# A decoder block on one core: norm scales made by one matmul with a constant matrix, squares summed on GpSimd at one place, and one step of the FFN moved

## The chip, the cores and the metric

The kernel runs on one core of a Trainium2 chip. A core has five engines with queues of their own: TensorE (PE; its weight loads are PEld), VectorE (DVE), ScalarE (ACT), GpSimd (POOL) and SyncE (SP, which issues DMAs here). They run at the same time and wait for each other by semaphores. The metric is the time of one execution in microseconds (us), as the median of several runs.

## The reference, cut to what matters

```python
def rmsnorm(x, g, eps=1e-6):
    return x * lax.rsqrt(jnp.mean(x * x, axis=-1, keepdims=True) + eps) * g

mod = silu(c) @ w_ada + b_ada                      # nine sections of 1024: shift, scale, gate, three times
h = rmsnorm(x, g_ffn1) * (1 + sc1) + sh1
x = x + 0.5 * gt1 * ((silu(h @ w1) * (h @ w3)) @ w2)      # FFN 1: 1024 -> 2816 -> 1024
h = rmsnorm(x, g_mix) * (1 + sc2) + sh2
x = x + gt2 * mixer(h)                             # attention, short convolution, output projection
h = rmsnorm(x, g_ffn2) * (1 + sc3) + sh3
x = x + 0.5 * gt3 * ((silu(h @ v1) * (h @ v3)) @ v2)      # FFN 2
return rmsnorm(x, g_final) * (1 + scf) + shf
```

x has 1024 tokens of 1024 values, all in fp32. There are four norms over all 1024 values of a token.

## The kernel before

**Layout.** X is kept in SBUF with the features across the 128 partitions (eight chunks k of 128) and the tokens along the free axis, in two halves of 512. So the mean of a norm runs over the partitions, and a norm is made in eight pieces q = 0 to 7, two halves of tokens for each of the four norms: q=0, 1 at the start, 2 and 3 at the end of the first FFN, 4 and 5 at the mixer's end, 6 and 7 at the end.

**How a norm is made.** ScalarE squares the chunks of a half (`square`), VectorE adds them into `SqSum` (`add_squares`, semaphore `ssum`; at the start in a loop of its own). TensorE then takes four fp32 matmuls with `Mean`, a column of 1/1024 (`mean`), which leave the means of 512 tokens as 128x4 in PSUM bank 6. ScalarE takes the root of that (`root`), VectorE the reciprocal, and copies each of the four columns over 128 columns (`spread`), and TensorE turns this back by four matmuls with the identity into a 128x512 tile of PSUM in which each partition holds the scale of every token (`bcast`, bank 7 or 6). The products with X (`nm` in an FFN's beginning, `norm_mul` elsewhere) read that bank.

**Precision.** A large product is three matmuls in a rounded form of fp32: operands are split into a high half, made on ScalarE (`prep_hi`, `t_hi`, `Bh`, `Wh`), and a low half, made on VectorE (`prep_lo`, `t_lo`, `Bl`, `Wl`).

**An FFN's up part.** The hidden units come in 22 pairs of groups; the first two are made plainly (192 matmuls, eight tiles), all others by a scheme of Strassen's kind with seven tiles instead of eight, 148 tiles in all. Its right-hand operands are sums of blocks of the modulated X; `t_add` and `t_lo` on VectorE and `t_hi` on ScalarE make them for tile kinds j = 1, 2, 4 and 6, once for each FFN, while the plain group runs. The one for j = 6 is called T4 here; the first tile that reads it is tile 14. The weights' halves are made AHEAD = 5 tiles before they are used. In the loop over t (from 8) stand: the weights of tile t+5, the eviction of tile t-1, every third step a sum of down weights, and a tile of the ada product for a later section (`ada_tile`, 128x1024; the first of them at t=9), whose weights GpSimd's queue loads 512 KB at a time into two buffers, `Ada`. SyncE's queue loads the up weights `Raw`, 512 KB each; a load into a buffer waits for the low half of the tile that read it last (`w_lo`).

**An FFN's down part** has seven passes of eleven tiles. In the last pass the norm of the first half of tokens is made between the tiles (`BEHIND`), and in the first FFN the mixer's first product follows.

**The mixer's end** is sixteen tiles t of the output projection (eight for each half), which VectorE adds into X (`add_out`, L1241), ScalarE squares and VectorE sums, with the means of q=4 and 5.

**Order.** No scheduler is at work: each engine's order is written out in its own block, and each waits for the others by semaphores with fixed counts. What stands behind a waiting instruction on the same engine waits with it.

Of the kernel before, what the change touches and what calls it, by code (L numbers as in the profile page):

```python
# [149 lines left out]
def program(nc, up_w, down_w, units, ada, x_t, cols_d, lam_d, rope_d, square_d, out_t):  # L150
    ctx = ExitStack()
    with ctx:
# [87 lines left out]
        Mean, _ = place("Mean", [P, 1])  # L240
# [684 lines left out]
        def _(dve):  # L925
# [121 lines left out]
            def up(ph):  # L1047
                if ph:
                    nm(ph, 0)
                    nm(ph, 1)  # L1050
# [65 lines left out]
            def down(ph):  # L1116
                q = 2 + 4 * ph
                for m in range(N_DOWN):
# [836 lines left out]
```

## Time and profile before

| | |
|---|---|
| median of 3 runs | 1944.05 us (1943.22 to 1945.5) |
| the profiled execution | 1939.83 us, span 1938.0 us |
| busy, share of the span | PE 95%, PEld 76%, DVE 66%, ACT 40%, POOL 14% |
| mean granted clock of TensorE | 0.984 |
| busiest group | L1435, matmuls 128x512: 442.9, 441.8 and 441.0 us for 1120 each |

The span is the time from the first to the last instruction; the profiled execution lies a little outside the three timed runs, which are separate executions. A granted clock of 1 is the full speed. Busy shares are averages over stages; matmuls of 512 columns overlap one another, so that a matmul's own length is more than the step from one to the next.

### The profile page before, as it was taken

The numbers are of one execution on the slowest core, as the hardware profiler recorded it, in microseconds if no ns is written. First come the engines' busy times: TensorE is split into PE (matmuls) and PEld (weight loads), VectorE is DVE, ScalarE is ACT, GpSimd is POOL, SyncE is SP. The second block draws the span as 40 slices with busy tenths as digits, with TensorE's granted clock in tenths as the row PEclk, the third lists the DMA queues.
The fourth block names the chain that finished last, engine by engine and source line by source line (L and its number), as shares of the span: only waits on it lengthen the run. The fifth ranks groups of instructions, "written<-read, shape, count | busy, mean of one in ns | idle before, by whom it ended". The sixth has DMA issues, their size and how long they took to land.

```text
span 1938.0 us, 22948 instructions
## 1 busy us (share of the span) xinstructions
PE 1839.6 (95%) x8248; PEld 1471.9 (76%) x8248; DVE 1283.6 (66%) x1978; ACT 782.2 (40%) x1401; POOL 263.8 (14%) x404
## 2 busy tenths in 40 slices
PE   5999999999999999999998897799999999999997
PEld 2778888888788877788866665577888888878885
DVE  5787777777576785535145767787666766567677
ACT  4733333333344563111135455574333333334445
POOL 2021211211220000000312330002111111122000
PEclk9999999999999999999999999999999999999998
DMA  8165565664774320111211100316445454487432
GB/s 310 55 223 212 190 222 189 214 205 167 270 216 145 99 99 33 33 55 33 87 44 28 38 23 1 130 55 201 169 169 178 169 196 152 150 272 214 136 96 89
DMA packets 99984, 269.76 MB, mean 139 GB/s; under 512 B 13088, under 2 KB 13472, under 8 KB 99744
## 3 DMA queue, kind: packets, MB, share of 16 engines
q1 hardware_dynamic: 62064, 146.30, 22.2%
q0 software_dynamic: 34304, 117.46, 17.9%
q10 hardware_dynamic: 3504, 4.53, 1.0%
q8 instruction: 66, 1.08, 0.2%
q14 instruction: 46, 0.38, 0.1%
HBM read 209.53 MB, written 54.53 MB: 136 GB/s over the span
## 4 chain that ended last, share of the span: by engine, by line
PE 83%; DVE 9%; ACT 3%; issue 2%; DMA 1%; POOL 1%; ACTq 1%; SPq 0%; DVEq 0%; POOLq 0%
PE PS L1435 59%; PE PS L1431 23%; DVE X L1241 1%; DVE NMax L1341 1%; ACTq L805 1%; PE PS L1838 1%; DMA TmpA<-TmpA 1%; DVE SqSum L1210 1%; POOL TmpA L526 0%; DVE TmpA L1228 0%; POOL NextQ L529 0%; DVE Ml L1164 0%; DMA X<-x_t 0%; DVE Wl L972 0%; DVE PR L1355 0%
## 5 line engine op out<-in xcount | busy, mean ns | idle before, releaser
L1435 PE MATMUL PS<-Bh,Wh 128*128 128x512 f32 x1120 | 442.9, 395 | 5.5 <-ACT T L604 5.5
L1435 PE MATMUL PS<-Bl,Wh 128*128 128x512 f32 x1120 | 441.8, 394 | 0.0
L1435 PE MATMUL PS<-Bh,Wl 128*128 128x512 f32 x1120 | 441.0, 394 | 0.0
L1435 PEld LDWEIGHTS PS<-Bh,Wh 128*128 128x128 f32 x1120 | 210.6, 188 | 57.5 <-DVE Wl L937 6.3
L1435 PEld LDWEIGHTS PS<-Bh,Wl 128*128 128x128 f32 x1120 | 210.5, 188 | 50.0
L1435 PEld LDWEIGHTS PS<-Bl,Wh 128*128 128x128 f32 x1120 | 210.7, 188 | 49.4
L1435 PE MATMUL PS<-Wh 128*128 128x512 f32 x616 | 240.3, 390 | 3.4 <-DVE Wl L972 1.7
L1435 PE MATMUL PS<-Wh,Wl 128*128 128x512 f32 x616 | 239.7, 389 | 0.0
L1435 PE MATMUL PS<-Wl,Wh 128*128 128x512 f32 x616 | 239.7, 389 | 0.0
L969 DVE TENSOR_TENSOR Wl<-RawB,Wh 128x512 fp32r<-128x512 f32 x154 | 106.6, 692 | 136.4 <-ACT Wh L579 135.3
L579 ACT ACTIVATE Wh<-RawB 128x512 fp32r<-128x512 f32 x154 | 97.5, 633 | 229.8 <-PE PS L1435 229.8
L604 ACT ACTIVATE T<-PS 128x512 f32<-128x512 f32 x120 | 71.8, 598 | 265.8 <-PE PS L1435 265.8
L937 DVE TENSOR_TENSOR Wl<-Sums,Wh 128x512 fp32r<-128x512 f32 x160 | 110.4, 690 | 91.0 <-ACT Wh L569 90.7
L1435 PEld LDWEIGHTS PS<-Wh 128*128 128x128 f32 x616 | 115.6, 188 | 28.5 <-DVE T L1003 2.5
L937 DVE TENSOR_TENSOR Wl<-Raw,Wh 128x512 fp32r<-128x512 f32 x136 | 92.9, 689 | 64.4 <-ACT Wh L569 63.8
L1435 PEld LDWEIGHTS PS<-Wh,Wl 128*128 128x128 f32 x616 | 115.6, 188 | 24.0
L1435 PEld LDWEIGHTS PS<-Wl,Wh 128*128 128x128 f32 x616 | 115.7, 188 | 23.8
L1431 PE MATMUL PS<-Hh,Mh 128*128 128x512 f32 x320 | 130.6, 408 | 2.4 <-DVE Hl L1234 1.3
L569 ACT ACTIVATE Wh<-Sums 128x512 fp32r<-128x512 f32 x160 | 98.2, 623 | 79.7 <-DVE Sums L955 52.0
L1431 PE MATMUL PS<-Hl,Mh 128*128 128x512 f32 x320 | 126.2, 394 | 0.0
L1431 PE MATMUL PS<-Hh,Ml 128*128 128x512 f32 x320 | 125.7, 393 | 0.0
L993 DVE TENSOR_TENSOR T<-T,PS 128x512 f32<-128x512 f32 x120 | 82.3, 686 | 44.9 <-PE PS L1435 42.3
(170 smaller groups left out, 2909.0 us busy)
## 6 DMA issues: line engine op xcount, KB each, us to landing
Raw<-up_w SPq DMA_DIRECT2D x88, 512.0 KB, 5.6
Ada<-ada POOLq DMA_DIRECT2D x72, 512.0 KB, 4.5
g_dram<-T SPq DMA_DIRECT2D x88, 256.0 KB, 2.2
W2s<-down_w POOLq DMA_DIRECT2D x88, 256.0 KB, 4.9
s_dram<-W2s POOLq DMA_DIRECT2D x88, 256.0 KB, 2.5
GQ<-g_dram POOLq DMA_DIRECT2D x88, 256.0 KB, 3.6
RawB<-s_dram SPq DMA_DIRECT2D x88, 256.0 KB, 3.0
RawB<-down_w SPq DMA_DIRECT2D x66, 256.0 KB, 2.7
```

The lines of the kernel that those rows point to most:

```text
L569: nc.scalar.activation(Wh[:, slot, :], src, ACT.Copy).then_inc(w_hi, 1)
L579: nc.scalar.activation(Wh[:, 4 + m % 4, :], RawB[:, m % 8, :], ACT.Copy).then_inc(w_hi, 1)
L604: nc.scalar.activation(T[:, 4 * w + q, :], PS[:, x + (j == 1), :], ACT.Copy).then_inc(acopy, 1)
L805: act.dma_start(to[a:a + 32, :], TmpA[a ^ 32:(a ^ 32) + 32, slot, :]).then_inc(shifted[j % 2], 16)
L937: nc.vector.tensor_tensor(Wl[:, slot, :], src, Wh[:, slot, :].bitcast(F32), ALU.subtract).then_inc(w_lo, 1)
L969: nc.vector.tensor_tensor(Wl[:, 4 + m % 4, :], RawB[:, m % 8, :], Wh[:, 4 + m % 4, :].bitcast(F32), ALU.subtract).then_inc(w_lo, 1)
L993: nc.vector.tensor_tensor(T[:, 4 * w + q, :], T[:, 4 * w + q, :], PS[:, x + (j != 4), :], ALU.add)\
L1210: nc.vector.tensor_tensor(SqSum[:, q % NH, :], SqSum[:, q % NH, :], Sq[:, d % 2, :], ALU.add)\
L1241: nc.vector.scalar_tensor_tensor(X[:, h, d, :], PS[:, bank, :], Gate[:, n, d:d + 1], X[:, h, d, :], ALU.mult, ALU.add).then_inc(evac, 1)
L1341: nc.vector.tensor_reduce(NMax[:, c:c + 1], scores(c, 0, i + 1), AX.X, ALU.max, negate=True)\
L1431: return nc.tensor.matmul(out, lhs, rhs, start=first, stop=last)
L1435: return nc.tensor.matmul(out, lhs, rhs, start=first, stop=last, skip_group_check=True)
```

## The change

The mean is one matmul with a 128x128 matrix `MeanD`, all 1/1024, as the stationary operand and `SqSum` as the moving one. Its result is already a 128x512 tile in which each partition holds the mean of every token, in bank 7 - q % 2. ScalarE takes the root of the whole tile into SBUF (`Norm`, two buffers in place of former scratch beside `Spread`), and VectorE inverts the tile in place (`inverse`). `spread` and `bcast` are gone, and the products read SBUF.

At the mixer's end the squares of q=5 are summed by GpSimd, with a semaphore of its own, `late_sum`; the mean, root and reciprocal of q=5 move into the second FFN's beginning, and some weight halves and products `nm` change places. The mean of q=2 waits for one more addition into X (24 instead of 23). In both FFNs T4 stands two steps later, at t=10 of the loop.

```diff
+        Norm = [Scales[0], Spread, Scales[1], Spread]
-        Mean, _ = place("Mean", [P, 1])
+        MeanD, _ = place("MeanD", [P, P])
...
+        def norm_of(q):
+            return Norm[q // 2][:, q % NH, :]
...
             # GpSimd, ahead of its block for the second FFN
+            for d in range(1, KT):
+                pool.wait_ge(sq_done, 5 * KT + d + 1)
+                if d >= 2:
+                    pool.wait_ge(late_sum, d - 1)
+                nc.gpsimd.tensor_tensor(SqSum[:, 1, :], SqSum[:, 1, :], Sq[:, d % 2, :], ALU.add).then_inc(late_sum, 1)
...
             # ScalarE, up
                 for c in range(NH * KT):
                     b_chunk(ph, c)
+                    if ph and c < KH:
+                        prep_hi(ph, KH + c)
+                    if ph and c == KH:
+                        root(5)
...
-                t_hi(ph, 3, 6)
                 for o in (11, 12):
                     prep_hi(ph, o)
                 for t in range(8, N_UP):
+                    if t == 10:
+                        t_hi(ph, 3, 6)
...
             def root(q):
                 act.wait_ge(mean_done, q + 1)
-                nc.scalar.activation(Root[:, 4 * (q % 2):4 * (q % 2) + 4], PS[:, 6, 0:4], ACT.Sqrt, ...
+                nc.scalar.activation(norm_of(q), PS[:, 7 - q % 2, :], ACT.Sqrt, ...
...
             # ScalarE, mixer's end
-            for o in range(4):
-                prep_hi(1, o)
-            root(5)
-            for o in range(4, 8):
-                prep_hi(1, o)
+                if t > KT + 3:
+                    prep_hi(1, t - KT - 4)
...
             # VectorE, up
-                t_add(ph, 3, 6)
-                t_lo(ph, 3, 6)
                 for o in (11, 12):
                     prep_lo(ph, o)
                 tiles = KT * len(ADA_IN[ph])
                 for t in range(8, N_UP):
+                    if t == 10:
+                        t_add(ph, 3, 6)
+                        t_lo(ph, 3, 6)
...
-            def spread(q):
-
+            def inverse(q):
                 dve.wait_ge(root_done, q + 1)
-                part = slice(4 * (q % 2), 4 * (q % 2) + 4)
-                nc.vector.reciprocal(Inv[:, part], Root[:, part]).then_inc(inv_done, 1)
-                dve.wait_ge(inv_done, q + 1)
-                nc.vector.tensor_copy(Spread[:, q % NH, :].rearrange("p (b c) -> p b c", b=4),
-                                      Inv[:, part].unsqueeze(2).to_broadcast([P, 4, P])).then_inc(spread_done, 1)
+                nc.vector.reciprocal(norm_of(q), norm_of(q)).then_inc(inv_done, 1)
...
             # TensorE, down
-                        pe.wait_ge(x_added, 28 * ph + 23)
+                        pe.wait_ge(x_added, 28 * ph + 24)
                         mean(q)
-                    if i == 6 and g == 5:
-                        bcast(q)
...
             def mean(q):
-                pe.wait_ge(ssum, (q + 1) * (KT - 1) if q >= NH else NH * (KT - 1))
-                for b in range(4):
-                    made = mm(PS[:, 6, b:b + 1], SqSum[:, q % NH, blk(b)], Mean[:], True, True)
-                made.then_inc(mean_done, 1)
+                pe.wait_ge(*sums_of(q, KT - 1) if q >= NH else sums_of(1, KT - 1))
+                mm(PS[:, 7 - q % 2, :], MeanD[:], SqSum[:, q % NH, :], True, True).then_inc(mean_done, 1)
-
-            def bcast(q):
-
-                pe.wait_ge(spread_done, q + 1)
-                for b in range(4):
-                    made = mm(PS[:, 7 - q % 2, blk(b)], Spread[:, q % NH, blk(b)], ident, True, True)
-                made.then_inc(bcast_done, 1)
```

VectorE in the first FFN, from the plain group to the loop, before (L1038 and L1044 on `Bl_63` are T4's sums and low halves, L955 a sum of weights and L937 the low halves of weights, L1184 the first ada tile):

```order
L980 TENSOR_TENSOR T<-T,PS 128x512 [waits silu_done,prod] x2
L1038 TENSOR_TENSOR X<-X 128x1024 [waits t_sum] x2
L1044 TENSOR_TENSOR Bl_63<-X,Bh_62 128x1024 [waits bt_hi] x2
L955 TENSOR_TENSOR Sums<-Raw 128x512 [waits w_lo]
L937 TENSOR_TENSOR Wl<-Sums,Wh 128x512 [waits w_hi] x2
L937 TENSOR_TENSOR Wl<-Raw,Wh 128x512 [waits w_hi] x2
L1184 TENSOR_SCALAR AdaSum<-Ada,CAct 128x1024 [waits cols_done,ada_loaded0]
L945 TENSOR_TENSOR Sums<-Raw 128x512 [waits up_loaded3,up_loaded2]
```

and of the changed kernel (the same are L1060, L1066, L977, L959 and L1208):

```order
L1002 TENSOR_TENSOR T<-T,PS 128x512 [waits silu_done,prod] x2
L977 TENSOR_TENSOR Sums<-Raw 128x512 [waits w_lo]
L959 TENSOR_TENSOR Wl<-Sums,Wh 128x512 [waits w_hi] x2
L959 TENSOR_TENSOR Wl<-Raw,Wh 128x512 [waits w_hi] x2
L1208 TENSOR_SCALAR AdaSum<-Ada,CAct 128x1024 [waits cols_done,ada_loaded0]
L1060 TENSOR_TENSOR X<-X 128x1024 [waits t_sum] x2
L1066 TENSOR_TENSOR Bl_63<-X,Bh_62 128x1024 [waits bt_hi] x2
L967 TENSOR_TENSOR Sums<-Raw 128x512 [waits up_loaded3,up_loaded2]
```

T4's four instructions stood ahead of the weights of tiles 11 to 14; now they stand behind these and behind the ada tile, which waits for its load. The second FFN has the same order.

ScalarE at the same place, before (L630 on `Bh_62` is T4's high halves, L569 those of weights, L604 the eviction of a tile):

```order
L591 ACTIVATE T<-PS 128x512 [waits prod] x2
L630 ACTIVATE Bh_62<-X 128x1024 [waits t_sum] x2
L569 ACTIVATE Wh<-Sums 128x512 [waits summed,half_used]
L569 ACTIVATE Wh<-Sums 128x512 [waits summed,prod]
L569 ACTIVATE Wh<-Raw 128x512 [waits up_loaded0,prod]
L569 ACTIVATE Wh<-Raw 128x512 [waits up_loaded1,prod]
L604 ACTIVATE T<-PS 128x512 [waits mul_done,prod]
L569 ACTIVATE Wh<-Raw 128x512 [waits up_loaded2,prod]
L604 ACTIVATE T<-PS 128x512 [waits mul_done,prod]
```

and of the changed kernel (L648, L587, L622):

```order
L609 ACTIVATE T<-PS 128x512 [waits prod] x2
L587 ACTIVATE Wh<-Sums 128x512 [waits summed,half_used]
L587 ACTIVATE Wh<-Sums 128x512 [waits summed,prod]
L587 ACTIVATE Wh<-Raw 128x512 [waits up_loaded0,prod]
L587 ACTIVATE Wh<-Raw 128x512 [waits up_loaded1,prod]
L622 ACTIVATE T<-PS 128x512 [waits mul_done,prod]
L648 ACTIVATE Bh_62<-X 128x1024 [waits t_sum] x2
L587 ACTIVATE Wh<-Raw 128x512 [waits up_loaded2,prod]
L622 ACTIVATE T<-PS 128x512 [waits mul_done,prod]
```

T4's high halves moved from ahead of four copies of weights to behind the first eviction of the loop, which is that of tile 8.

VectorE at the mixer's end, before (L1241 adds a projection's tile into X, L1210 sums squares, L1217 and L1219 are the reciprocal and the spread of q=4 and, lower down, q=5):

```order
L1241 SCALAR_TENSOR_TENSOR X<-PS,Gate,X 128x512 [waits job_done]
L1210 TENSOR_TENSOR SqSum<-SqSum,Sq 128x512 [waits ssum,sq_done]
L1217 RECIPROCAL Inv<-Root 128x4 [waits root_done]
L1219 COPY Spread<-Inv 128x512 [waits inv_done]
L1241 SCALAR_TENSOR_TENSOR X<-PS,Gate,X 128x512 [waits job_done]
L1210 TENSOR_TENSOR SqSum<-SqSum,Sq 128x512 [waits ssum,sq_done]
L1241 SCALAR_TENSOR_TENSOR X<-PS,Gate,X 128x512 [waits job_done]
L1210 TENSOR_TENSOR SqSum<-SqSum,Sq 128x512 [waits ssum,sq_done] x2
L937 TENSOR_TENSOR Wl<-Raw,Wh 128x512 [waits w_hi] x4
L1217 RECIPROCAL Inv<-Root 128x4 [waits root_done]
L1219 COPY Spread<-Inv 128x512 [waits inv_done]
L937 TENSOR_TENSOR Wl<-Raw,Wh 128x512 [waits w_hi] x4
```

and of the changed kernel (L1260 the add, L1239 the reciprocal, L1044 the product, L959 a weight's low half, L1050 that of X):

```order
L1260 SCALAR_TENSOR_TENSOR X<-PS,Gate,X 128x512 [waits job_done] x4
L1239 RECIPROCAL Scales_107<-Scales_107 128x512 [waits root_done]
L1260 SCALAR_TENSOR_TENSOR X<-PS,Gate,X 128x512 [waits job_done]
L1044 TENSOR_TENSOR X<-X,Scales_107 128x512 [waits x_stored0,inv_done]
L959 TENSOR_TENSOR Wl<-Raw,Wh 128x512 [waits w_hi]
L1260 SCALAR_TENSOR_TENSOR X<-PS,Gate,X 128x512 [waits job_done]
L1044 TENSOR_TENSOR X<-X,Scales_107 128x512 [waits x_stored0,inv_done]
L959 TENSOR_TENSOR Wl<-Raw,Wh 128x512 [waits w_hi]
L1260 SCALAR_TENSOR_TENSOR X<-PS,Gate,X 128x512 [waits job_done]
L1044 TENSOR_TENSOR X<-X,Scales_107 128x512 [waits x_stored1,inv_done]
L959 TENSOR_TENSOR Wl<-Raw,Wh 128x512 [waits w_hi]
L1044 TENSOR_TENSOR X<-X,Scales_107 128x512 [waits x_stored1,inv_done]
```

The squares' sums of q=5 left VectorE, the products with the scales moved up between the last adds, and the weights' low halves between the products.

## Rows read from the trace of the kernel before

**Rows 1.** Shares of the span by engine on the chain that ended last

```profile
PE 83%; DVE 9%; ACT 3%; issue 2%; DMA 1%; POOL 1%; ACTq 1%; SPq 0%; DVEq 0%; POOLq 0%
```

**Rows 2.** VectorE groups: operation, shapes, xcount | busy us, mean ns | idle

```profile
L1348 DVE RECIPROCAL RSum<-Sum 128x2 f32<-128x2 f32 x32 | 5.2, 161 | 19.6 <-ACT PR L827 19.6
...
L1219 DVE COPY Spread<-Inv 128x512 f32<-128x512 f32 x8 | 3.4, 427 | 0.3
...
L1317 DVE RECIPROCAL Inv<-Root 128x8 f32<-128x8 f32 x8 | 1.6, 200 | 22.4 <-ACT Root L784 22.4
L1217 DVE RECIPROCAL Inv<-Root 128x4 f32<-128x4 f32 x8 | 1.4, 176 | 10.0 <-ACT Root L712 10.0
```

**Rows 3.** ScalarE groups, the same view

```profile
L604 ACT ACTIVATE T<-PS 128x512 f32<-128x512 f32 x120 | 71.8, 598 | 265.8 <-PE PS L1435 265.8
...
L630 ACT ACTIVATE Bh<-X 128x1024 fp32r<-128x1024 f32 x16 | 17.0, 1063 | 18.2 <-DVE X L1038 17.6
```

**Rows 4.** Timeline of the start: start, length, engine, line, xcount [idle <-releaser]

```profile
19.81 1.84 PE L1431 MATMUL PS<-Mean,SqSum 128*128 128x1 f32 x8 [19.81 <-DVE SqSum L1261]
...
24.75 0.75 DVE L1184 TENSOR_SCALAR AdaSum<-AdaSecond,CAct 128x1024 f32<-128x1024 f32 x1
...
30.00 1.28 DVE L1022 TENSOR_TENSOR X<-X,PS 128x512 f32<-128x512 f32 x2 [3.12 <-PE PS L1431]
...
30.79 10.46 PE L1431 MATMUL PS<-AdaFirst,CAct 128*1 128x512 f32 x24
```

**Rows 5.** Timeline of VectorE around T4, first FFN

```profile
97.73 2.35 DVE L1038 TENSOR_TENSOR X<-X 128x1024 f32<-128x1024 f32 x2
100.08 2.36 DVE L1044 TENSOR_TENSOR Bl<-X,Bh 128x1024 fp32r<-128x1024 f32 x2
...
106.05 0.75 DVE L1184 TENSOR_SCALAR AdaSum<-Ada,CAct 128x1024 f32<-128x1024 f32 x1 [0.36 <-DMA Ada<-ada]
```

**Rows 6.** Timelines of TensorE and of SyncE's queue, same place

```profile
105.43 0.77 PE L1435 MATMUL PS<-Bh,Wh 128*128 128x512 f32 x1 [2.74 <-ACT T L604]
...
105.72 0.89 SPq L379 DMA_DIRECT2D Raw<-up_w  x2
```

**Rows 7.** Windows: stretch, busy of PE, PEld, DVE, ACT, POOL; PEclk, DMA, GB/s

```profile
103.00:108.00 5.00, 2.57 (x6) 2.14 (x7) 4.49 (x9) 3.66 (x7) 0.53 (x1) 0.73 0.81 293
108.00:112.00 4.00, 4.00 (x17) 3.19 (x17) 4.00 (x7) 1.24 (x3) 1.08 (x2) 0.91 0.99 339
```

**Rows 8.** Timelines of the first FFN's last passes: TensorE, ScalarE, VectorE

```profile
688.74 1.05 PE L1431 MATMUL PS<-Mean,SqSum 128*128 128x1 f32 x8 [0.40 <-DVE X L1112]
...
695.70 0.26 ACT L712 ACTIVATE Root<-PS,EpsC 128x4 f32<-128x4 f32 x1
...
696.55 0.69 DVE L966 TENSOR_TENSOR GQ<-GQ,GQ 128x512 f32<-128x512 f32 x1
...
710.28 0.47 PE L1435 MATMUL PS<-Wh 128*128 128x512 f32 x1 [1.75 <-DVE Wl L972]
...
727.74 0.95 PE L1431 MATMUL PS<-Mean,SqSum 128*128 128x1 f32 x8
...
732.48 1.28 DVE L1228 TENSOR_TENSOR TmpA<-X,PS 128x512 f32<-128x512 f32 x2 [2.82 <-PE PS L1431]
```

**Rows 9.** Timelines of the mixer's end: VectorE, then TensorE

```profile
1243.84 2.06 DVE L1241 SCALAR_TENSOR_TENSOR X<-PS,Gate,X 128x512 f32<-128x512 f32 x3
...
1252.14 0.75 DVE L1241 SCALAR_TENSOR_TENSOR X<-PS,Gate,X 128x512 f32<-128x512 f32 x1
...
1262.57 0.79 PE L1431 MATMUL PS<-Bh,Wh 128*128 128x512 f32 x1 [3.21 <-DVE Bl L1028]
```

**Rows 10.** GpSimd groups: an addition of this shape

```profile
L529 POOL TENSOR_TENSOR NextQ<-NextQ,TmpA 128x512 f32<-128x512 f32 x6 | 10.2, 1692 | 0.9
```

**Rows 11.** Timeline of VectorE at the end

```profile
1922.56 1.48 DVE L1210 TENSOR_TENSOR SqSum<-SqSum,Sq 128x512 f32<-128x512 f32 x2
...
1928.64 1.28 DVE L1228 TENSOR_TENSOR TmpA<-X,PS 128x512 f32<-128x512 f32 x2 [2.17 <-PE PS L1431]
```

More of the change, by code:

```diff
@@ L227, in program @@
         Spread, _ = place("Spread", [P, NH, HALF], like=z_at + 8 * K)
+        Scales = [place(f"Scales{n}", [P, NH, HALF], like=a)[0] for n, a in enumerate((t_at + 12 * K, base + 40 * K))]
+        Norm = [Scales[0], Spread, Scales[1], Spread]
         TmpA, _ = place("TmpA", [P, 2, HALF], like=tmp_at)
@@ L274, in flat, with sums_of @@
             return ap.rearrange("p a b -> p (a b)")
+        def norm_of(q):
+            return Norm[q // 2][:, q % NH, :]
+        def sums_of(q, d):
+            if q == 5:
+                return late_sum, d
+            return ssum, (KT - 1) * (q - (q > 5)) + d
         def scores(c, first, last):
@@ L491, in block_of @@
                 pool.wait_ge(prod, N_FFN * ph + 8)
-                pool.wait_ge(bcast_done, 2 + 4 * ph)
+                pool.wait_ge(inv_done, 2 + 4 * ph)
                 load_w2(ph, 0)
@@ L704, in square @@
                     act.wait_ge(mean_done, q - 1)
+                elif d >= 3:
+                    act.wait_ge(*sums_of(q, d - 2))
                 else:
-                    act.wait_ge(ssum, q * (KT - 1) + max(d - 2, 0))
+                    act.wait_ge(*sums_of(q - 1, KT - 1))
                 out = Sq[:, d % 2, :] if d else SqSum[:, q % NH, :]
@@ L1047, in up @@
             def up(ph):
-                if ph:
-                    nm(ph, 0)
-                    nm(ph, 1)
                 for c in range(NH * KT):
-                    if ph and c + 2 < NH * KT:
+                    if ph and 4 <= c + 2 < NH * KT:
+                        if c + 2 == KT:
+                            inverse(5)
                         nm(ph, c + 2)
                     b_chunk_lo(ph, c)
+                    if ph and c < KH:
+                        prep_lo(ph, KH + c)
                     if ph == 0 and c < KT:
@@ L1131, in down @@
                     if i == 6 and g == 3:
-                        spread(q)
+                        inverse(q)
                     if ph == 0 and i == 6 and g in (5, 6, 9):
@@ L1146, in down @@
                 add_squares(q + 1, KT - 1)
-                spread(q + 1)
+                inverse(q + 1)
                 for k in range(KT):
@@ L1268, in _ @@
             for q in range(NH):
-                spread(q)
+                inverse(q)
             for k in range(KT):
@@ L1411, in _ @@
                 add_out(JOBS["end"] - 16, 1, t, t % BANKS)
-                q, d = 4 + t // KT, t % KT
-                if d >= 2:
-                    add_squares(q, d - 1)
-                if d == KT - 1:
-                    add_squares(q, d)
-                if t == KT + 5:
-                    spread(4)
-            for o in range(4):
-                prep_lo(1, o)
-            spread(5)
-            for o in range(4, 8):
-                prep_lo(1, o)
+                if 2 <= t <= KT:
+                    add_squares(4, t - 1)
+                if t == KT + 4:
+                    inverse(4)
+                if t > KT + 4:
+                    nm(1, t - KT - 5)
+                    prep_lo(1, t - KT - 5)
+            nm(1, 3)
+            prep_lo(1, 3)
             up(1)
@@ L1448, in plain_group @@
                     for k in range(KT):
+                        if ph and h == 0 and k == 2:
+                            mean(5)
                         pe.wait_ge(b_lo, 24 * ph + KT * h + k + 1)
@@ L1606, in project_new @@
                         mean(3)
-                    if h == 0 and k == KT + 1:
-                        bcast(3)
             def out_job(bank, ns, t):
@@ L1865, in _ @@
                 out_job(t % BANKS, (U_WO2 + 1,), t)
-                if t == KT + 3:
+                if t == KT + 2:
                     mean(4)
-                if t == KT + 7:
-                    bcast(4)
-            mean(5)
-            bcast(5)
             up(1)
@@ L1874, in _ @@
             mean(7)
-            bcast(7)
 def kernel(**inputs):
```

25 lines of the change are left out of this document (10 added, 15 removed).

## The prediction

> **What bounds the kernel now.** Read the chain of waits first [rows 1]: TensorE makes 83% of it, and VectorE 9%. Inside the long runs of matmuls nothing is to be won by this change; what it touches are the seams where TensorE waits for a norm or for T4. So I went from the chain to the timelines of five seams and read, for each, which wait ends last:
> - the start, where VectorE waits 3.12 us for the spread scale to come back through TensorE [rows 4];
> - the first tiles behind the plain group of each FFN, where TensorE waits 2.74 us for a ScalarE eviction that stands behind T4 [rows 6];
> - the last pass of each FFN's down part, where TensorE waits 1.75 us for a half that VectorE makes late [rows 8];
> - the mixer's end, where TensorE waits 3.21 us for the first low half of the second FFN [rows 9];
> - the end, a bare chain SqSum, mean, root, reciprocal, spread, broadcast, product [rows 11].
>
> **The price on which most hangs: a reciprocal over 512 columns.** Before, VectorE inverts 128x4 and spreads the result with one copy; now it inverts a whole 128x512 tile, eight times. The trace has reciprocals of 2, 4 and 8 columns: 161, 176 and 200 ns [rows 2]. That is 7.5 and 6.0 ns per column, 39/6 = 6.5 over both steps. 512 columns then take 161 + 510 x 6.5 = 3.5 us. Bounds: the two steps alone give 3.2 and 4.0; and if the wide form streams as other operations do, 0.65 (a product of 512 columns, 1.28 for two [rows 8]) or even the copy's 0.43 [rows 2]. I take 3.5, because the three rows are the same operation and lie on one line that is far steeper than a streamed one. It replaces 0.18 + 0.43 [rows 2]. 
>
> The other prices. The root on 512 columns from PSUM: 0.60, as the ScalarE eviction of that shape, for 0.26 [rows 3, 8]. The mean: one fp32 matmul of 512 columns is two records of 10.46/24 = 0.44 us [rows 4], so 0.87 us at the full clock and 1.75 at half of it, about the old eight records (1.05 at full clock, 1.84 at the start [rows 4, 8]). The broadcast goes, some 1 us of TensorE each time. The products read SBUF instead of PSUM, 0.65 either way.
>
> **Start: +1.4.** The mean begins at 19.81 [rows 4] and takes 1.75 there; with 0.15 to land and the root's 0.6 the first reciprocal begins at 22.3 and ends at 25.8. The second mean and root lie beside it. The second reciprocal ends at 29.3, and only then begins the first AdaSum tile, which stood at 24.75: 4.55 later. The wait of 3.12 for the broadcast is gone; 1.4 stays, and all that hangs on AdaSum (the loads of Raw, the modulation, the first matmul) moves with it.
>
> **T4 two steps later, in each FFN: +4.5, twice 9.0.** Before, T4's subtractions (97.73) and low halves (100.08) run while the first Ada tile is still in flight; that tile then starts at 106.05 and has waited 0.36 for its DMA [rows 5]. In the new order the tile of step 9 stands ahead of T4 of step 10 on VectorE, which is done with the low halves of tiles 11 to 14 at about 101 and then sits idle for the DMA. T4 starts at 106.75, its second half is there at 109.1, ScalarE's second copy at 110.2 (1.06 each [rows 3]), then a weight's high half (0.6) and the eviction of tile 9 (0.60). Tile 11 of TensorE needs that eviction and starts at 111.4. Before, tile 10 started at 105.43 [rows 6]; 12 matmuls at 0.235 us (17 in 4 us [rows 7]) and 1.4 for the clock put tile 11 at 109.6. The clock: TensorE had idled 2.74, the window's mean granted clock is 0.73, between its two levels, and the 6 matmuls up to 108 took 0.43 each [rows 7]. The new idle time (tiles 8 to 10 end at about 105.3, so 6 us) pays those 1.4 as well: 111.4 + 1.4 - 109.6 = 3.2. To that comes Raw: SP issues its next two loads when tile 14's low half is there, 105.72 before [rows 6], about 101 now, so 1 MB joins the queue in front of the Ada tile while the DMA engines are 81% busy at 293 GB/s [rows 7]; at that rate it is 3.6 us, shared with the tile between 0 and 2.5 of delay. I take 1.3. The second FFN has the same order and the same dependence on its own load.
>
> **End of the first FFN: +5.1.** The mean of q=2 now waits for the 24th add instead of the 23rd (its bank is the whole bank 7), 0.7 later than 688.74, and TensorE's tiles and ScalarE's next copies with it. The root stood at 695.70; now 696.4, with 0.6 for 0.26 it ends at 697.0, and the reciprocal at 700.5. VectorE's next instruction stood at 696.55 [rows 8]: 3.9 later. From there VectorE and ScalarE work in a closed chain up to the half that TensorE awaited at 710.28, so that wait grows from 1.75 to over 5, less the broadcast's 0.9. An idle time of that length cost 1.4 of clock above; it falls in two pieces here, I take 0.8. The norm of q=3 then goes from its mean through 1.0 + 0.6 + 3.5 = 5.1 to the product, against 4.7 before (mean 727.74, product 732.48, which waited for the broadcast's place in TensorE's queue [rows 8]): 0.4.
>
> **Mixer's end: -1.8.** VectorE is rid of seven additions. The first stands at 1243.84 with three adds of the output [rows 9]; now it goes on to step 12 by 1247.1. There the reciprocal waits for root(4), and that stands on ScalarE behind square(5,3), which waits for GpSimd's first addition (about 1245.7 to 1247.2; up to 1.69 a piece [rows 10]): root at 1248.5, reciprocal to 1252.0. Three rounds of add, product and low half (1.9) put the last add at 1255.9, for 1252.14 [rows 9]. Behind it ScalarE needs a square, a high half and two modulated copies, 2.6 us, and VectorE one low half: the first matmul at 1259.95 instead of 1262.57 [rows 9]. The mean of q=5 in the stream takes 0.87 back. GpSimd's last sum is there at about 1258.7, and TensorE asks for it at 1267, so the added wait behind k=1 is free; the queue behind it would be the whole plain group.
>
> **End of the second FFN: +5.0.** The same 3.9 on the same VectorE chain in the last pass, and then the bare chain: from 1924.04 (1922.56 + 1.48) to 1928.64 it took 4.6 [rows 11]; now mean 1.5 (between 0.87 and 1.75), root 0.6, reciprocal 3.5 and hops, 5.7.
>
> **Sum.** 1.4 + 9.0 + 5.1 - 1.8 + 5.0 = +18.7 us. On the profiled execution's 1939.83 that is 1958.5; the median of the runs shown, 1944.05, lies 4.2 above that execution, so 1962.7 in its terms.
>
> **Rivals.**
> 1. The wide reciprocal streams (not slower). The price falls to 0.65; the sum holds it seven times on the path (two at the start, two at the first FFN's end, one at the mixer's end, two at the end), so 7 x 2.85 = 20 us go: -1.3, 1942.8. The sign turns at 0.83 us, and below 1.4 us the change would be within what can be told. For it: wide operations of every other kind stream; against it: the three rows. 9%.
> 2. T4's move does what it says: the Ada tile is there before VectorE asks, and the stall of 2.74 and its 1.4 of clock go in both FFNs: -8.3 for +9.0, total +1.4, 1945.4. Against it: the tile's wait at 106.05, when VectorE came 4.7 us later than it will. 8%.
> 3. The reciprocal costs more per column than the mean slope, 7.5 ns as between 2 and 4 columns: 4.0 us, 7 x 0.5 more, 1966. By the Trainium skill's page above it would be 1969. 12%.
> 4. Rivals 1 and 2 together: 18.7 - 20 - 17.3 = -18.6, 1925. 3%.
> The forecast itself has 66%; 2% are left for other mishaps, on the slow side.
>
> **How the numbers follow.** A measurement of this kernel tells about 0.2%, 3.9 us, from no change. Forecast, rival 3 and the rest are slower: 0.80. Rivals 1 and 2 are the same: 0.16, rival 1 reaching a little below. Faster: 0.04. The range: Raw's delay 0 to 2.5 in both FFNs (-2.6 to +2.4), the reciprocal 3.2 to 4.0 (-2 to +3.5), the clock at the first FFN's end (-0.8 to +0.6), the last mean (-0.6 to +0.3), and some us for seams that I followed through four engines: 1950 to 1970. It leaves out rivals 1, 2 and 4.
>
> **What the new profile would show.** Right: RECIPROCAL 128x512 x8 near 3.5 us; VectorE waiting 4 to 6 us for DMA Ada in front of the first Ada tile of each FFN, T4 behind it, and TensorE idle for some 6 us or more ahead of tile 11 rather than 2.74 ahead of tile 10; TensorE waiting 4 to 5 us in all for low halves of GQ in the last pass; the first plain matmul of the second FFN some 2.6 us nearer to the mixer's last tile; no wait at mean(5). Wrong: a reciprocal under 1.4 us, or no wait for DMA Ada; either alone takes the loss away.

## The result, and the profile after

| | before | changed |
|---|---|---|
| median | 1943.95 us | 1964.12 us (1960.39 to 1967.5, 4 runs) |
| ratio | | 1.0102, 95% interval 1.009 to 1.0114 |
| span of the profiled execution | 1938.0 us | 1958.6 us |

The change is slower by 20.2 us; 18.7 was forecast. The spans of the two profiled executions differ by 20.6. Where these went can be read from TensorE's timeline, by comparing the start of the same instruction in both traces. The column on the right says what the forecast had for the stretch; the 0.87 us of the mean of q=5, which the forecast counts at the mixer's end, stand where the traces have them, behind the first product of FFN 2.

| stretch ends with | before | changed | added in the stretch | forecast |
|---|---|---|---|---|
| first product of FFN 1 | 50.83 | 53.49 | +2.66 | +1.4 |
| fourth product of its down part | 505.13 | 511.24 | +3.45 (T4) | +4.5 |
| first norm matmul of the convolution | 749.86 | 760.12 | +4.15 (last pass, q=2, 3) | +5.1 |
| the same, fourth | 798.13 | 809.95 | +1.56 | 0 |
| first product of the last output projection | 1233.01 | 1245.38 | +0.55 | 0 |
| first product of FFN 2 | 1262.57 | 1274.55 | -0.39 (mixer's end) | -2.6 |
| fourth product of its down part | 1711.37 | 1727.42 | +4.07 (T4, mean of q=5) | +5.4 |
| the end | 1938.0 | 1958.6 | +4.55 (q=6, 7) | +5.0 |

On the chain of waits TensorE's share of the span fell from 83% to 81%, and DMA's rose from 1% to 2% [rows 1]:

```profile
PE 81%; DVE 9%; ACT 3%; issue 2%; DMA 2%; POOL 1%; ACTq 1%; SPq 0%; DVEq 0%; POOLq 0%
```

**Prices.** The groups of VectorE, ScalarE, TensorE and GpSimd that answer [rows 2, 3, 10] (operation, shapes, xcount | busy us, mean ns | idle before):

```profile
L1239 DVE RECIPROCAL Spread<-Spread 128x512 f32<-128x512 f32 x4 | 13.4, 3352 | 8.1 <-ACT Spread L737 8.1
L1239 DVE RECIPROCAL Scales<-Scales 128x512 f32<-128x512 f32 x4 | 13.3, 3337 | 2.9 <-ACT Scales L737 2.9
```

```profile
L737 ACT ACTIVATE Spread<-PS,EpsC 128x512 f32<-128x512 f32 x4 | 2.7, 687 | 4.6 <-PE PS L1447 4.6
```

```profile
L1447 PE MATMUL PS<-SqSum,MeanD 128*128 128x512 f32 x16 | 10.8, 776 | 28.6 <-DVE SqSum L1280 19.9 <-DVE SqSum L1234 6.6 <-DVE X L1136 2.1
```

```profile
L561 POOL TENSOR_TENSOR SqSum<-SqSum,Sq 128x512 f32<-128x512 f32 x7 | 9.7, 1385 | 98.1 <-ACT Sq L733 97.7
```

A reciprocal over 512 columns takes 3.34 us, where 3.5 was taken. From the 161 ns of two columns [rows 2] that is (3345 - 161)/510 = 6.24 ns for each further one. The 4.4 us estimated from the Trainium skill's repeat count of 8 (VectorE: DVE Perf Modes, "Walkthrough: the 8-slice pipeline in each mode") was not borne out; 6.24 ns is six cycles of the 0.96 GHz clock that the same page gives under "Specifications", not eight. The root is 0.69, not 0.60.

**T4, first FFN.** Timelines of VectorE, TensorE and SyncE's queue, which answer [rows 5, 6]:

```profile
109.00 0.75 DVE L1208 TENSOR_SCALAR AdaSum<-Ada,CAct 128x1024 f32<-128x1024 f32 x1 [5.48 <-DMA Ada<-ada]
109.67 2.35 DVE L1060 TENSOR_TENSOR X<-X 128x1024 f32<-128x1024 f32 x2
112.01 2.36 DVE L1066 TENSOR_TENSOR Bl<-X,Bh 128x1024 fp32r<-128x1024 f32 x2
```

```profile
114.26 0.77 PE L1451 MATMUL PS<-Bh,Wh 128*128 128x512 f32 x1 [6.31 <-ACT T L622]
```

```profile
103.55 1.23 SPq L391 DMA_DIRECT2D Raw<-up_w  x2
```

VectorE waits 5.48 us for the Ada load, T4 stands behind it, and TensorE waits 6.31 us ahead of tile 11 instead of 2.74 ahead of tile 10. In the second FFN the two waits are 3.69 and 5.35. In the first FFN the difference, 6.31 - 2.74 = 3.57, is what the stretch lost (3.45). In the second it is 2.61 of the 4.07. Another 0.86 is the mean of q=5, which sets the products behind it back by that much, and the rest is time at the lower clock:

```profile
1281.95 1.02 PE L1447 MATMUL PS<-SqSum,MeanD 128*128 128x512 f32 x2
```

**The first FFN's last pass**, answering [rows 8]:

```profile
702.42 0.69 ACT L737 ACTIVATE Spread<-PS,EpsC 128x512 f32<-128x512 f32 x1
```

```profile
703.14 3.35 DVE L1239 RECIPROCAL Spread<-Spread 128x512 f32<-128x512 f32 x1 [1.75 <-ACT Spread L737]
```

```profile
695.51 1.13 PE L1447 MATMUL PS<-SqSum,MeanD 128*128 128x512 f32 x2 [1.05 <-DVE X L1136]
...
714.33 0.47 PE L1451 MATMUL PS<-Wh 128*128 128x512 f32 x1 [2.60 <-DVE Wl L994]
...
720.07 0.47 PE L1451 MATMUL PS<-Wh 128*128 128x512 f32 x1 [1.17 <-DVE Wl L994]
```

The reciprocal ends at 706.49; without the 6.12 by which everything is late, that is 700.4 (forecast 700.5). TensorE's 1.75 became 2.60 + 1.17, with 1.05 ahead of the mean, and the clock fell behind it, as the windows show (columns as in [rows 7]):

```profile
715.00:719.00 4.00, 3.90 (x11) 2.68 (x9) 1.90 (x3) 2.44 (x4) 0.00 (x0) 0.57 0.00 0
776.50:780.00 3.50, 3.50 (x10) 2.69 (x9) 1.26 (x3) 0.42 (x1) 0.00 (x0) 0.51 0.46 153
```

At 0.57 and 0.51 TensorE is near the lower level, 1.2 GHz. The fall at 776.5 is all of the 1.56 in the convolution. TensorE had idled 1.86 us just before it; in the trace of before it idled as long at the same place, and the clock stayed (the wait of before, that of the changed kernel, and the window of before):

```profile
764.81 1.05 PE L1431 MATMUL PS<-MeanG,Sq 128*128 128x2 f32 x8 [1.86 <-ACT Sq L780]
```

```profile
775.07 1.05 PE L1447 MATMUL PS<-MeanG,Sq 128*128 128x2 f32 x8 [1.86 <-ACT Sq L805]
```

```profile
766.30:769.80 3.50, 3.50 (x17) 2.85 (x16) 1.20 (x3) 0.36 (x1) 0.00 (x0) 1.00 0.45 150
```

So that term is no work of the change: the fall is there as well in two kernels below (E5 and E6) that alter nothing in the norms, and it is missing in E1, which has all of the new norms. Of the eleven traces of this document nine have it; only before's and E1's do not. The profiled execution of before, at 1939.83 us, is thus an undisturbed one, faster than every timed run of that kernel (1942.48 and more).

### The profile page after: what moved, and what is told of

The parts are those of the page before. It is cut to its first block, busy times and chain, and to the rows that moved or that the text cites. A ratio compares the mean times of both kernels' runs of the same rounds, so it can differ in the third digit from the quotient of the medians.

```text
span 1958.6 us, 22714 instructions
## 1 busy us (share of the span) xinstructions
PE 1837.3 (94%) x8136; PEld 1461.2 (75%) x8136; DVE 1302.7 (67%) x1963; ACT 784.9 (40%) x1401; POOL 272.1 (14%) x411
## 4 chain that ended last, share of the span: by engine, by line
PE 81%; DVE 9%; ACT 3%; issue 2%; DMA 2%; POOL 1%; ACTq 1%; SPq 0%; DVEq 0%; POOLq 0%
PE PS L1451 58%; PE PS L1447 23%; DVE X L1260 1%; DVE NMax L1360 1%; ACTq L830 1%; PE PS L1838 1%; DMA Ada<-ada 1%; DMA TmpA<-TmpA 1%; DVE SqSum L1234 1%; POOL TmpA L538 0%; DVE Wl L994 0%; DVE TmpA L1247 0%; DVE Wl L991 0%; POOL NextQ L541 0%; DMA X<-x_t 0%
## 5 line engine op out<-in xcount | busy, mean ns | idle before, releaser
L1451 PE MATMUL PS<-Bh,Wh 128*128 128x512 f32 x1120 | 443.0, 396 | 11.7 <-ACT T L622 11.7
L622 ACT ACTIVATE T<-PS 128x512 f32<-128x512 f32 x120 | 71.7, 597 | 262.7 <-PE PS L1451 262.7
L959 DVE TENSOR_TENSOR Wl<-Sums,Wh 128x512 fp32r<-128x512 f32 x160 | 110.2, 689 | 90.9 <-ACT Wh L587 90.7
L959 DVE TENSOR_TENSOR Wl<-Raw,Wh 128x512 fp32r<-128x512 f32 x136 | 94.3, 696 | 65.1 <-ACT Wh L587 64.8
L587 ACT ACTIVATE Wh<-Sums 128x512 fp32r<-128x512 f32 x160 | 98.3, 623 | 79.9 <-DVE Sums L977 54.0
```

The costliest lines, as they stand in the source:

```text
L587: nc.scalar.activation(Wh[:, slot, :], src, ACT.Copy).then_inc(w_hi, 1)
L622: nc.scalar.activation(T[:, 4 * w + q, :], PS[:, x + (j == 1), :], ACT.Copy).then_inc(acopy, 1)
L959: nc.vector.tensor_tensor(Wl[:, slot, :], src, Wh[:, slot, :].bitcast(F32), ALU.subtract).then_inc(w_lo, 1)
L1451: return nc.tensor.matmul(out, lhs, rhs, start=first, stop=last, skip_group_check=True)
```

## The experiments

E1 to E4, E5 to E7, and E10 and E11 each ran beside the kernel before (medians 1945.28, 1944.67 and 1944.45); the numbers 8 and 9 are not used. The changed kernel did not run again beside them: what is said to be less than it is taken from its 1964.12, whose four runs lie 7 us apart, so that a difference of a few us rests on the traces.

**E1. T4 put back, all else as changed.**

```diff
+                t_add(ph, 3, 6); t_lo(ph, 3, 6)     # and t_hi on ScalarE
                 for o in (11, 12):
...
-                    if t == 10:
-                        t_add(ph, 3, 6); t_lo(ph, 3, 6)
```

> The changed kernel with T4 put back to its old place on VectorE and ScalarE; all else as changed. Theory (T4 queues behind an ada tile that waits for its load): the two places where the changed kernel lost 3.5 and 4.1 us against before go back to before's, so 7.6 us less than the changed kernel's 1964.1, 1956.5; TensorE waits 2.7 us ahead of tile 10 in both FFNs instead of 6.3 and 5.4 ahead of tile 11, and VectorE's wait for DMA Ada falls from 5.5 to under 1 us. Rival (the load is late by itself, T4's place does not matter): no change, 1964.

Measured: 1957.28, ratio to before 1.0057 (1.0041 to 1.0074). The waits are before's again:

```profile
110.53 0.76 DVE L1206 TENSOR_SCALAR AdaSum<-Ada,CAct 128x1024 f32<-128x1024 f32 x1 [0.41 <-DMA Ada<-ada]
```

```profile
109.86 0.47 PE L1449 MATMUL PS<-Bh,Wh 128*128 128x512 f32 x1 [2.74 <-ACT T L622]
```

In the second FFN TensorE waits 3.57 rather than 2.74. The two stretches stay 1.3 and 2.8 us longer than before's, where the changed kernel's are 3.45 and 4.07 longer: in the second stand 0.83 of that wait and 0.86 of the mean of q=5, and in both the lower clock takes some 1.4 more in this execution (half of the time at that level is 4.7 and 4.6 us, 3.3 in each before). The rival falls.

**E6. T4 alone moved, in the kernel before** (the same lines, the other way round).

> The kernel before with T4 alone moved as in the change: behind the ada tile, at step 10 on both engines. Theory (this part loses by itself): +7.6 us, as the two places did in the changed kernel, 1953; VectorE idle 4 to 6 us for DMA Ada ahead of the ada tile, TensorE idle 5.4 to 6.5 us ahead of tile 11 in both FFNs. Rival (it loses only together with the later start of the changed kernel): within 0.2% of before, 1945.

Measured: 1952.08, ratio 1.0035 (1.0023 to 1.0047), 7.4 us more. VectorE and TensorE:

```profile
106.89 0.75 DVE L1186 TENSOR_SCALAR AdaSum<-Ada,CAct 128x1024 f32<-128x1024 f32 x1 [5.88 <-DMA Ada<-ada]
```

```profile
112.15 0.76 PE L1437 MATMUL PS<-Bh,Wh 128*128 128x512 f32 x1 [6.73 <-ACT T L604]
```

T4's move loses alone. E1 and E6 split the change: 12.0 for the norms and the mixer's end, 7.4 for T4, 19.4 together.

**E2. VectorE's part of T4 ahead of the ada tile.**

```diff
+                    if t == 9:
+                        t_add(ph, 3, 6); t_lo(ph, 3, 6)
                     for y in range(tiles):
                         if ada_step(ph, y) == t:
                             ada_tile(ADA_IN[ph][y // KT], y % KT)
```

> The changed kernel, with VectorE's part of T4 moved by one place only: ahead of the ada tile of step 9 instead of behind it; ScalarE's part stays. Theory (the loss is the queue behind the load, not T4 being late): T4 fills VectorE's idle time, TensorE waits under 0.7 us at tiles 10 and 11, so the waits of 6.3 and 5.4 us go, and with them the half clock behind each (6.8 us at half speed, 3.4 us each): 18.5 us less than 1964.1, about 1945.6. Rival (T4 is late because VectorE has too much before it, and the load only shows what would be idle anyway): no more than T4 put back gives, 1956.5 or above.

Measured: 1953.43, ratio 1.0036 (1.0022 to 1.005); 10.7 us less than the changed kernel, not 18.5, but 3.9 less than T4's old place.

```profile
104.12 2.35 DVE L1060 TENSOR_TENSOR X<-X 128x1024 f32<-128x1024 f32 x2
106.46 2.36 DVE L1066 TENSOR_TENSOR Bl<-X,Bh 128x1024 fp32r<-128x1024 f32 x2
110.50 0.75 DVE L1208 TENSOR_SCALAR AdaSum<-Ada,CAct 128x1024 f32<-128x1024 f32 x1 [1.67 <-DMA Ada<-ada]
```

```profile
113.20 0.47 PE L1451 MATMUL PS<-Bh,Wh 128*128 128x512 f32 x1 [1.45 <-ACT T L622]
...
117.40 0.47 PE L1451 MATMUL PS<-Bh,Wh 128*128 128x512 f32 x1 [1.21 <-DVE T L1015]
```

T4 now runs in the time in which VectorE would wait for the load. What was missed: behind the wait for ScalarE's eviction (1.45) stands another, for VectorE's own work behind the late ada tile (1.21); the second FFN has one of 0.93. So 8.1 us of waiting go, not 11.7. The clock no longer falls behind them (granted clock 1.00 from 113.20 to 118.00 and from 1329.70 to 1334.00), but that was worth some 3.8 us and not 6.8, since in the changed kernel part of each fall lies in the wait itself and TensorE works only 3.5 and 4.1 us at the lower level.

**E10. T4 where the change has it, the Ada loads issued first.**

```diff
-                load_w2(ph, 0)
                 for x in range(2):
                     load_ada(ph, x)
+                load_w2(ph, 0)
```

> The changed kernel, T4 where the change put it, with GpSimd's queue issuing the first two Ada loads of each FFN ahead of the four W2s loads instead of behind them. Theory (T4 is late by nothing but the ada tile's load ahead of it): the tile is there some 5 us earlier (2.1 us of issue, and 1 MB less in front of it, 3.6 us at 293 GB/s), VectorE's wait for DMA Ada falls from 5.5 and 3.7 to 1 or less, TensorE's waits of 6.3 and 5.4 us to some 1.5, about 8 us less: 1956. Rival (VectorE's next waits take over, for the W2s tiles that now land later): the waits stay above 4 us, 1962.

Measured: 1950.99, ratio 1.003 (1.0018 to 1.0042), 13.1 us less than the changed kernel.

```profile
103.91 0.75 DVE L1208 TENSOR_SCALAR AdaSum<-Ada,CAct 128x1024 f32<-128x1024 f32 x1 [0.62 <-DMA Ada<-ada]
104.58 2.35 DVE L1060 TENSOR_TENSOR X<-X 128x1024 f32<-128x1024 f32 x2
```

```profile
109.17 0.47 PE L1451 MATMUL PS<-Bh,Wh 128*128 128x512 f32 x1 [1.45 <-ACT T L622]
```

The order of T4 is the change's, and only the load ahead of it is earlier: the loss is gone, and more (the two stretches are 2.3 and 1.7 us shorter than before's). In the first FFN's first 70 us, 6.31 - 1.94 = 4.4 us of the changed kernel's idle time of TensorE go (1.94 is the 1.45 and a wait of 0.49 behind it), and the clock does not fall behind tile 11, which gives 1.8 more (half of the time in which TensorE worked at the lower level, from the granted clock: 3.18 in the changed kernel, 1.42 here).

**E3. Inversion left out.**

```diff
-                nc.vector.reciprocal(norm_of(q), norm_of(q)).then_inc(inv_done, 1)
+                nc.vector.tensor_scalar(norm_of(q), norm_of(q), 1.0, None, ALU.mult).then_inc(inv_done, 1)
```

> The changed kernel with each of the eight wide reciprocals replaced by a multiplication of the tile by 1.0; this leaves the inversion out of the norms. Theory (seven of the eight lie on the path, 3.35 us each against 0.65 or less): 7 x 2.7 = 18.9 us less than the changed kernel's 1964.1, 1945; a clock fall less in the last pass of the first FFN may add 1.7. Rival (most of them lie beside other work and only the start and the end count, three in all): 3 x 2.7 = 8 less, 1956.

Measured: 1953.43, ratio 1.0036 (1.0022 to 1.005), 10.7 less: between the two. By stretches, set against the changed kernel: the first FFN's end -1.6 instead of +4.15, so 5.8 for two reciprocals, of which some 1.7 is the clock, which does not fall in the last pass here (granted clock 1.00 from 709 to 716); the second's -0.9 instead of +4.55, 5.4; the mixer's end 1.8; the start only 0.9, for two. That is 13.9, as much as five reciprocals at 2.7 and not seven. The spans of the two profiled executions differ by only 6.9, for two reasons: T4's two stretches, in which no reciprocal stands, came out 4.3 slower in this execution (TensorE's waits 6.47 and 6.47, with more work at the lower clock), and the attention, which the edit does not touch, 2.6 slower. The price of a wide operation that streams is there too:

```profile
L1239 DVE TENSOR_SCALAR Spread<-Spread 128x512 f32<-128x512 f32 x4 | 1.7, 428 | 8.5 <-ACT Spread L737 8.5
```

**E7. One ScalarE instruction earlier at the start.** The two reciprocals gave 0.9 of the 2.66; the rest had to be elsewhere. Before, ScalarE's copy AdaRow and the 16 small matmuls of TensorE that read it:

```profile
41.29 1.01 ACT L753 ACTIVATE AdaRow<-PS 1x1024 f32<-1x1024 f32 x1
```

```profile
42.35 2.20 PE L1431 MATMUL PS<-Ones,AdaRow 1*128 1x1 f32 x16 [1.10 <-ACT AdaRow L753]
```

In the changed kernel ScalarE and TensorE, and TensorE's clock, answering [rows 4]:

```profile
40.66 1.15 ACT L587 ACTIVATE Wh<-Raw 128x512 fp32r<-128x512 f32 x2 [3.14 <-DMA Raw<-up_w]
...
42.57 1.00 ACT L778 ACTIVATE AdaRow<-PS 1x1024 f32<-1x1024 f32 x1
```

```profile
43.71 3.54 PE L1447 MATMUL PS<-Ones,AdaRow 1*128 1x1 f32 x16 [5.27 <-ACT AdaRow L778]
```

```profile
43.80:47.20 3.40, 3.40 (x17) 3.38 (x17) 1.81 (x3) 1.85 (x4) 0.00 (x0) 0.50 0.00 0
```

TensorE, rid of the broadcast, ended its ada matmuls at 38.44 instead of 41.25, and then waited longer, 5.27 us instead of 1.10, for a copy (AdaRow) that stands on ScalarE behind copies of Raw whose loads were still on their way. Behind that wait the 16 small matmuls ran at the lower level (granted clock 0.50, and 1.00 from 42.40 to 43.80 before) and took 3.54, 2.20 before. The copy began 1.28 later and the matmuls took 1.34 longer: this is the 2.66, but for 0.04.

```diff
-            for o in range(4):
-                prep_hi(0, o)
             act.wait_ge(row_used, KT)
             nc.scalar.activation(AdaRow[0:1, :], flat(PS[0:1, 0:2, :]), ACT.Copy).then_inc(row_done, 1)
-            for o in range(4, 8):
+            for o in range(8):
                 prep_hi(0, o)
```

> The changed kernel with one ScalarE instruction moved: the copy AdaRow at the start stands ahead of the four copies of up weights that wait for their loads, not behind them. In the changed kernel TensorE waits 5.27 us for it, and its 16 small matmuls behind take 3.54 us, against 1.10 and 2.20 before. Theory (the start is 2.66 us later by this queue and by the clock that falls in the longer wait, not by the two reciprocals in front): the wait falls to about 1.1, the small matmuls to 2.2, and the first product of the first FFN starts 1.4 us or more earlier, at 52.1 or less instead of 53.5, then bound by the sums of AdaSum. Rival (the two reciprocals delay everything, as forecast): it stays at 53.5.

Measured: 1962.53, ratio to before 1.0089 (1.0075 to 1.0103).

```profile
38.07 2.07 PE L1445 MATMUL PS<-Ones,AdaRow 1*128 1x1 f32 x16 [1.19 <-ACT AdaRow L776]
45.65 3.57 PE L1445 MATMUL PS<-Ones,AdaSum 128*128 128x1 f32 x16 [5.50 <-DVE AdaSum L1209]
51.96 0.79 PE L1445 MATMUL PS<-Bh,Wh 128*128 128x512 f32 x1 [2.74 <-DVE Bl L1048]
```

The small matmuls are at 2.07 and the first product 1.53 earlier; it now waits for the sums of AdaSum, as expected. The rival falls for this part; 1.1 us are left that hang on those sums. That the reciprocals delay these is argued from their order, not tested on top of this edit.

**E4. GpSimd's sums cut to two columns.**

```diff
-                nc.gpsimd.tensor_tensor(SqSum[:, 1, :], SqSum[:, 1, :], Sq[:, d % 2, :], ALU.add)...
+                nc.gpsimd.tensor_tensor(SqSum[:, 1, 0:2], SqSum[:, 1, 0:2], Sq[:, d % 2, 0:2], ALU.add)...
```

The rows of the changed kernel that led to it (VectorE, GpSimd, TensorE, mixer's end, answering [rows 9]):

```profile
1261.29 3.35 DVE L1239 RECIPROCAL Scales<-Scales 128x512 f32<-128x512 f32 x1
...
1266.99 1.09 DVE L1044 TENSOR_TENSOR X<-X,Scales 128x512 f32<-128x512 f32 x1
1268.01 1.75 DVE L959 TENSOR_TENSOR Wl<-Raw,Wh 128x512 fp32r<-128x512 f32 x1
...
1271.54 1.75 DVE L1044 TENSOR_TENSOR X<-X,Scales 128x512 f32<-128x512 f32 x1
```

```profile
1267.82 1.39 POOL L561 TENSOR_TENSOR SqSum<-SqSum,Sq 128x512 f32<-128x512 f32 x1 [0.28 <-ACT Sq L733]
1271.16 1.59 POOL L561 TENSOR_TENSOR SqSum<-SqSum,Sq 128x512 f32<-128x512 f32 x1 [1.95 <-ACT Sq L733]
```

```profile
1274.55 0.80 PE L1447 MATMUL PS<-Bh,Wh 128*128 128x512 f32 x1 [11.57 <-DVE Bl L1050]
```

> The changed kernel with GpSimd's seven sums at the mixer's end cut to two columns each; this leaves most of the sum of squares of q=5 out. In the changed kernel three VectorE operations there took 1.09, 1.75 and 1.75 us instead of 0.68 while GpSimd added. Theory (two-input VectorE operations on SBUF wait for GpSimd's additions): they go back to 0.68, TensorE's wait of 11.6 us ahead of the second FFN is some 2.6 us shorter, the time 1961.5. Rival (they are slow by the tile that they now read, SBUF in place of PSUM): they stay at 1.1 to 1.75, no change.

Measured: 1960.00, ratio 1.0075 (1.0056 to 1.0093).

```profile
1262.45 3.35 DVE L1239 RECIPROCAL Scales<-Scales 128x512 f32<-128x512 f32 x1 [0.58 <-ACT Scales L737]
...
1268.15 0.68 DVE L1044 TENSOR_TENSOR X<-X,Scales 128x512 f32<-128x512 f32 x1
1268.75 0.68 DVE L959 TENSOR_TENSOR Wl<-Raw,Wh 128x512 fp32r<-128x512 f32 x1
```

```profile
1273.46 0.80 PE L1447 MATMUL PS<-Bh,Wh 128*128 128x512 f32 x1 [10.33 <-DVE Bl L1050]
```

The same operations take 0.68. From the mean of q=4 to the first product it is 1258.55 to 1273.46, 14.9 us, for 1256.83 to 1274.55, 17.7: 2.8 us less. Of these 2.25 lie between the reciprocal's start and the first product (11.01 for 13.26), and they are the price of the sums that VectorE was to be rid of. The other 0.56 lies ahead of the reciprocal, where VectorE waits for TensorE's last projections, and TensorE's granted clock is 0.56 in the changed kernel (1257.40 to 1261.20) and 1.00 here (1259.10 to 1262.90). TensorE's own wait is only 1.24 shorter, not 2.6, because at the full clock it comes to the wait sooner. The median fell by 4.1; what is beyond 2.8 is no more than the changed kernel's runs differ among themselves. The rival falls. The Trainium skill (SBUF — State Buffer, "Who interferes with whom") has the rule: a VectorE instruction with two SBUF inputs contends with a GpSimd instruction that reads SBUF. The trace agrees: the operations of 1.09 and 1.75 us all have two inputs in SBUF, and the product got its second one there by this change. The additions into X, which read PSUM, took 0.74 beside GpSimd, and the reciprocal, with one input, its usual 3.35.

**E5 and E11. The faster version.** The norms of before, with T4 as in E2 (E5), and also the Ada loads as in E10 (E11).

> The kernel before (its norms and mixer's end unchanged), with T4 alone moved: VectorE's part into step 9 ahead of the ada tile, ScalarE's into step 10. In the changed kernel this place gave 3.9 us less than T4's old place (1957.3 against 1953.4). Theory (T4 fills the time in which VectorE waits for the load, whatever the norms are): 3.9 us less than before as well, and TensorE's two waits of 2.74 us down to 1.5 or less; 1941 where before has 1945. Rival (the gain came from the changed kernel's later start, which let the load land earlier in its FFN): no gain, 1945.

> The fastest version so far (the kernel before with T4 ahead of the ada tile at step 9, 1940.9), with the same exchange of loads on GpSimd's queue. Theory: VectorE's wait for Ada there was 0.8 us, so at most that goes in each FFN, 0 to 1.6 us less, 1940. Rival (the W2s sums at step 10 then wait, ahead of weight halves on VectorE): 1 to 4 us more, 1943.

Measured: E5 1940.91, ratio 0.9977 (0.9967 to 0.9987); E11 1939.23, ratio 0.9969 (0.9957 to 0.9981). TensorE's first wait behind the plain group, 2.74 in before, in E5:

```profile
110.33 0.47 PE L1437 MATMUL PS<-Bh,Wh 128*128 128x512 f32 x1 [0.58 <-ACT T L604]
```

In E11 the first wait over 0.5 us there is 1.15, for an addition two tiles on, and the second FFN has none. E11 beats both kernels, by 5.2 and 24.9 us.

## Why the prediction was right

**The price of the reciprocal**: right, 3.34 for 3.5. The three narrow rows lay on one steep line, and the wide form lies a little under it. Rivals 1, 3 and 4 fall with it. The count of seven on the path, on which rival 1's price rests, was too high: without the inversion the seams give 13.9 us back, as much as five (E3).

**T4**: right in mechanism and in sign, +3.45 for +4.5 in the first FFN, and +3.2 in the second, where 0.86 of the 4.07 is the mean of q=5. E6 shows that it loses alone, E10 that the loss goes when the load in front comes earlier and T4 stays; rival 2 falls. The clock term was also as said: both kernels pay it behind the wait, once in each FFN (with the fall at the first product 3.31 us before and 3.18 now, by the same working, in the first FFN's first 70 us), so that only the longer wait counts. What was too large is the delay by the Raw load issued earlier. SyncE did issue it as forecast, at 103.55 (100.9 without the 2.66 by which this FFN begins later; about 101 in the forecast). But the ada tile began at 109.00 for 106.05, 2.95 later, so that beside the 2.66 only 0.3 is left for Raw, where 1.3 was taken. Tile 11 began at 111.6 by the same reckoning (114.26 - 2.66), and the forecast without Raw had 111.4.

**End of the first FFN**: right in place and chain, to 0.1 us at the reciprocal's end, +4.15 for +5.1. TensorE's waits in the stretch grew by 3.8 (4.88 to 8.69 in all) and the clock, which does not fall there in before's trace, cost 1.7 instead of 0.8; 5.5 - 4.15 = 1.4 is work that TensorE no longer has, where 0.9 was counted.

**End of the second FFN**: +4.55 for +5.0. VectorE's part of the bare chain, answering [rows 11]:

```profile
1941.87 1.48 DVE L1234 TENSOR_TENSOR SqSum<-SqSum,Sq 128x512 f32<-128x512 f32 x2
1945.76 3.35 DVE L1239 RECIPROCAL Spread<-Spread 128x512 f32<-128x512 f32 x1 [2.42 <-ACT Spread L737]
1949.15 1.29 DVE L1247 TENSOR_TENSOR TmpA<-X,Spread 128x512 f32<-128x512 f32 x2
```

From the last sum's end (1943.35) to the first product it took 5.8, for 4.6 before and 5.7 in the forecast.

**The start**: this step failed, +2.66 for +1.4. The forecast let the two reciprocals pass to the first product through AdaSum; the path that ended last went through Raw's loads, the copy AdaRow and the small matmuls (1.28 + 1.34). E3 shows that without them only 0.9 of the 2.66 goes, since the Raw loads, issued 4.4 us earlier there (29.22 for 33.60), reach ScalarE only 1.0 earlier. What was not seen is the rest: TensorE that ends earlier idles longer, and its clock is down when it goes on, a term that the forecast did not have. E7 takes 1.5 of it back with one copy; its 1.1 is near the 1.4 of the forecast's own path.

**Mixer's end**: this step failed. With the mean of q=5 counted as the forecast counts it, the place lost 0.5 (-0.39 + 0.86) where -1.8 was forecast; up to the first product it gained 0.4 for 2.6. The step "three rounds of add, product and low half (1.9)" took undisturbed operations; three of them stood beside GpSimd's sums, and the chain became 2.25 longer (E4). Without that the -0.39 would be -2.6, the forecast's value.

**Not in the forecast**: 1.56 by a clock fall in the convolution that comes and goes between executions, and 0.55 in the attention, which the change doesn't touch. The errors partly cancel. In the profiled executions the two places of T4 and the ends of both FFNs came out 3.8 us lower than forecast in all, and the start, the mixer's end and these two terms 5.6 higher. That the total is only 1.5 us off in the medians, where one term alone is off by 2.2, is in part luck.

The signs that were named came in the main: the wait for DMA Ada was 5.48 and 3.69 us (4 to 6 forecast), TensorE's 6.31 and 5.35 (some 6 or more), the waits for halves of GQ 3.8 (4 to 5), and no wait stood at the mean of q=5; the first product of FFN 2 came 0.4 us nearer, not 2.6.

What stays open: why the same idle time of 1.86 us is followed by a fall of the clock in some executions and not in others, and how much of E3's slower T4 stretches and attention is that.

## What to carry to other kernels

Price an operation at the new width from rows of the same operation at other widths: one matmul that returns a value already spread saves a broadcast, but it makes whoever inverts it pay for every copy, here 3.34 us for 0.18 + 0.43. Before moving an independent step in an in-order queue, look for the instruction that waits there for a load: behind it the step pays the load's lateness, ahead of it the step runs in time that was idle (E2, E5), and the load itself may be issued earlier (E10, E11). Work given to GpSimd was not free here for a VectorE that reads two operands from SBUF beside it (E4).

## What the runs showed of the hardware that was not expected

- A 128x512 reciprocal takes 3.34 to 3.35 us, 6.24 ns for each column beyond two, the same beside GpSimd's additions as alone.
- VectorE's two-input SBUF operations of 0.68 us took up to 1.75 beside a GpSimd addition of 1.4 to 1.6 us.
- TensorE ended its first matmuls 2.8 us earlier at the start, and its next 16 small ones took 3.54 us for 2.20: the clock was at its lower level behind the longer wait (5.27 for 1.10).
